# Expert gates in blocks of 48 tokens in place of 32

## The edit

The block of gates is 48 tokens: the gate array in DRAM has four blocks in place of six, each gate piece of one expert in a block is 48 words in place of 32, and a store is 3 MB in place of 2 MB. block_gates takes 6144 words in place of 4096, and the spare part behind it shrinks from 3072 to 1024 words, so that what follows stays where it was. The load of four tiles' gates brings the same bytes, in contiguous pieces of 768 bytes (4 x 48 words) in place of 512 (4 x 32).

```diff
-TB = 32
+TB = 48
 DENSE = 192
 OWN = T - DENSE
...
         big.start()
         block_gates = big.take(EXPERTS_SIDE, TB)
-        spare = big.take(6 * CHUNK)
+        spare = big.take(2 * CHUNK)
         u_slots = [None, big.take(D)]
```

## The computation

```python
def peer_ffn(h, wq, subkeys, u_tab, v_tab):
    ...
    best, pos = lax.top_k(cand, PEER_TOPK)
    eidx = jnp.take_along_axis(cidx, pos, axis=-1)
    gate = jax.nn.softmax(best, axis=-1).astype(h.dtype)
    ...
    def expert_block(args):
        hx, ex, gx = args
        act = jax.nn.gelu(jnp.einsum('td,tkd->tk', hx, u_tab[ex]))
        return jnp.einsum('tk,tkd->td', act * gx, v_tab[ex])
```

## The kernel as it stood

| What | Value |
|---|---|
| median of three runs | 3828.37 us |
| the profiled execution's own time | 3846.25 us |
| its span | 3844.5 us |
| share of the span: PE, DVE, ACT, POOL | 89%, 70%, 32%, 12% |
| first start of L2877, last start of L2881 (V pass) | 1522.6 us, 2130.7 us |
| gate stores (L2757), 2048 KB each | 6, from 1112.5 to 1358.3 us |
| their time to landing, lowest / median / highest | 8.4 / 9.5 / 11.0 us |
| gate loads (L2736), 384 KB each, median to landing | 32, 8.2 us |
| activation loads (L2735), 384 KB each, median to landing | 32, 6.5 us |
| ScalarE's copies into block_gates (L2935) | 48, median 1130 ns |
| stretch 1170 to 1270 us: busy PE, DVE, ACT | 93.11, 98.17, 49.15 us |
| the same: granted clock of TensorE, DMA share, GB/s | 0.98, 0.94, 353 |
| stretch 1530 to 2130 us: busy PE, DVE, ACT | 582.35, 481.35, 265.95 us |
| the same: granted clock of TensorE, DMA share, GB/s | 0.99, 0.95, 365 |

### One profiled run, no edit

How to read it: one execution, slowest core, us unless ns; L and a number is a source line. 1 busy time by engine, 2 the same in 40 slices (tenths; PEclk the granted TensorE clock), 3 DMA queues, 4 the chain that set the end, 5 groups by cost and what they waited for, 6 DMA issues and landing times. The chain is left out here.

```text
span 3844.5 us, 43044 instructions
## 1 busy us (share of the span) xinstructions
PE 3440.2 (89%) x17195; PEld 2708.1 (70%) x17195; DVE 2697.3 (70%) x3331; ACT 1246.8 (32%) x1339; POOL 451.0 (12%) x419
## 2 busy tenths in 40 slices
PE   7989878998899999999999799987988998999898
PEld 5756556798799998878777586576844776443576
DVE  6855778799999986778878646555446445795564
ACT  3323233334344534444444333213311101200333
POOL 0011111101111121232322000020000211000000
PEclk8888888999899999999999899998999999899899
DMA  9973477657799998999999453206552112553563
GB/s 361 379 240 123 127 268 283 238 197 272 272 335 350 355 360 304 382 367 376 378 376 370 163 196 101 77 6 209 189 185 93 29 44 61 150 152 121 190 231 142
DMA packets 294599, 870.08 MB, mean 226 GB/s; under 512 B 33584, under 2 KB 108436, under 8 KB 242432
## 3 DMA queue, kind: packets, MB, share of 16 engines
q1 hardware_dynamic: 257616, 670.64, 49.8%
q0 software_dynamic: 34320, 190.40, 13.1%
q10 hardware_dynamic: 2464, 6.29, 0.4%
HBM read 820.22 MB, written 46.38 MB: 225 GB/s over the span
## 5 line engine op out<-in xcount | busy, mean ns | idle before, releaser
L2899 ACT ACTIVATE expert_w_high<-expert_w 128x2048 fp32r<-128x2048 f32 x256 | 490.7, 1917 | 746.5 <-DMA expert_w<-in_peer_v_dram 300.1
L2807 PE MATMUL bank<-h_halves,expert_w_high 128*128 128x384 f32 x2048 | 628.4, 376 | 72.9 <-DVE expert_w_low L2476 72.0
L2476 DVE TENSOR_TENSOR expert_w_low<-expert_w,expert_w_high 128x2048 fp32r<-128x2048 f32 x256 | 585.1, 2286 | 148.9 <-ACT expert_w_high L2899 146.9
L294 DVE TENSOR_TENSOR weights_low<-weights,weights_high 128x1024 fp32r<-128x1024 f32 (+4 forms) x288 | 338.1, 1177 | 304.9 <-ACT weights_high L277 301.5
L2808 PE MATMUL bank<-h_halves,expert_w_low 128*128 128x192 f32 x2048 | 526.7, 257 | 0.0
L2807 PEld LDWEIGHTS bank<-h_halves,expert_w_high 128*128 128x128 f32 x2048 | 402.4, 196 | 85.7 <-DVE expert_w_low L2476 85.4
L277 ACT ACTIVATE weights_high<-weights 128x1024 fp32r<-128x1024 f32 (+4 forms) x288 | 293.6, 1022 | 475.4 <-PE bank L322 385.4
L2808 PEld LDWEIGHTS bank<-h_halves,expert_w_low 128*128 128x128 f32 x2048 | 409.1, 200 | 0.0
L2876 PE MATMUL bank<-expert_w_high,gated_acts_halves 128*128 128x512 f32 x512 | 203.0, 397 | 21.5 <-DVE expert_w_low L2476 21.4
L3154 PE MATMUL bank<-s_gates_w,x_rows 128*128 128x512 f32 x448 | 202.7, 613 | 0.1
L2878 PE MATMUL bank<-expert_w_high,gated_acts_halves 128*128 128x512 f32 x512 | 201.7, 394 | 0.0
(11 more groups left out here) (721 smaller groups left out, 6834.9 us busy)
## 6 DMA issues: line engine op xcount, KB each, us to landing
expert_w<-in_peer_u_dram SPq DMA_DIRECT2D x128, 1024.0 KB, 6.8
expert_w<-in_peer_v_dram SPq DMA_DIRECT2D x128, 1024.0 KB, 9.4
weights<-in_ada_w_dram SPq DMA_DIRECT2D x88, 512.0 KB, 9.2
weights<-in_w_out_dram SPq DMA_DIRECT2D x32, 1024.0 KB, 13.6
weights<-in_w_in_dram SPq DMA_DIRECT2D x32, 960.0 KB, 9.7
weights<-in_w_in_dram SPq DMA_DIRECT2D x32, 928.0 KB, 9.7
weights<-in_w_in_dram SPq DMA_DIRECT2D x56, 512.0 KB, 7.0
s_gates_w<-in_w_in_dram SPq DMA_DIRECT2D x56, 512.0 KB, 3.7
```

Of the source, the lines that this page charges most:

```text
L294: dve.tensor_tensor(self.low[:, u % self.UNITS_HELD, :, 0:n], self.buf[b][:, k:k + self.UNIT, 0:n], self.high[:, u % self.UNITS_HELD, :, 0 ...
L2476: dve.tensor_tensor(wl[:, n % RING, :], w_sb[:, n % RING, :], wh[:, n % RING, :], ALU.subtract).then_inc(wl_ready, 1)
L2807: pe.matmul(o[:, 0:2 * DENSE], uh[:, b, k, :], acts.both[:, k, :, 0:DENSE], start=(k == 0), stop=False)
L2899: act.activation(wh[:, n % RING, :], w_sb[:, n % RING, :], ACT.Copy).then_inc(wh_ready, 1)
```

## Measured

The kernel needs nearly the same time, 0.25% more.

The changed kernel takes 3841.07 us (median of six runs, 3839.36 to 3843.43) beside 3829.82 us for the kernel before on the same chip: a ratio of 1.0025, 95% interval 1.0014 to 1.0035. It is slower by 5 to 13 us.

A forecast was written before the change was run, and what follows sets the result against it. The prediction took VectorE to bound the U pass and PE, with gaps opened by DMA, the V pass. 3828.4 us less 8 for the V pass plus 1.5 for longer bursts gave about 3822 us, range 3809 to 3833.

The forecast's parts named there:

- What bounds the two passes: U pass: VectorE the limit, 98% busy; V pass: PE at 0.227 us per matmul, at most 27 us to be had.
- a burst delays the next weight tile: U pass: each longer gate store holds back the tile behind it some 3 us more.
- The price of the longer bursts: U pass: four stores of 3 MB in place of six of 2 MB, counted as 1 to 2 us lost.
- The gain of the V pass: V pass gate loads: 256 packets fewer in each of 32 loads, 13 us of DMA time, 8 us counted.
- price per packet: V pass DMA: estimated 26 ns per packet, beside 35 ns per KB, solved from two queues.
- ScalarE's wait for the longer store: U pass: ScalarE makes the same 48 copies, which may wait a little for the longer store; no size given.
- The way to the other side: 3 MB stores starve VectorE some 5 us per block, V pass gains only 3 us: about 3840 us; chance of slower 0.12.

## Looking back

### Why the prediction was wrong

The main cause of the loss: a gate store of 3 MB goes into SyncE's queue as one burst between two loads of U tiles, and what is transferred behind it comes so late that VectorE, the busiest engine there (98% busy from 1170 to 1270 us before), stands still. The three buffers of the ring of U tiles cover most of the lateness behind 2 MB and not that behind 3 MB. VectorE waited 22.4 us between 1080 and 1400 us in place of 10.3, and the U pass grew from 750.6 to 758.2 us. With the same 3 MB per block spread behind three tiles, from memory that needs no wait, the kernel took 1.0003 of before (0.9989 to 1.0017) and the U pass 750.4 us; whole behind one tile, from the same memory, 1.0037 (1.0020 to 1.0055) and 761.1 us.

Point by point:

- **What bounds the two passes: right.** VectorE and its supply of tiles in the U pass, PE in the V pass: its pitch stayed 0.227 us, and at most 27 us were to be had there.
- **That a burst delays the next weight tile, by some 3 us more when it is longer: right.** The tile behind a store landed 10.5 to 13.4 us after its issue with 2 MB and 15.3 to 16.2 us with 3 MB, by the means 3.7 us more. The Trainium skill says on its page "DMA: Bandwidth & Descriptors", under "Queues, rings and completion order", that on each DMA engine the descriptors of one issuing engine's ring are taken in order. By that rule the tile waits behind the store's 3 MB; the traces agree, as far as they show it: each of the four stores landed first, and the tile behind it 5 to 6.5 us later. The order in one queue is not the whole of it: one of the four long waits was for a gathered row on GpSimd's queue, which landed 14.5 us after its issue. How the lateness is shared between the order and the load on the DMA engines is not shown.
- **The price of the longer bursts, forecast as 1 to 2 us lost: this step failed.** The forecast took 3 us more for each of four bursts, 12 us, and then set two fewer bursts against it. The waits from which it started don't give so much back: 9.3 us over six bursts are 1.6 us each, 3 us for two, and the loss would be 9 us and not 1 to 2. Nor do the bursts cost alike: five of the six cost VectorE less than 1 us each in the trace of before (up to 2.0 us with only the loading half changed, whose stores are the same), and the last 8.8 us. Leaving out two that cost next to nothing gives next to nothing back. VectorE's waits grew by 12.1 us; the U pass grew by 7.6 us in this pair of traces, and by 10.7 us from the mean of the four kernels without such a burst to that of the four with one. With the storing half of the change alone the kernel took 1.0059 of before (1.0039 to 1.0078).
- **The gain of the V pass, forecast as 8 us: its price per packet was too high, the gain itself stays open.** The forecast solved 26 ns per packet from two queues of different kinds, which made 13 us of DMA time, and let PE see 8. The change itself is the better measure: the share of SyncE's queue in 16 engines' 590 us fell from 69.5% to 68.0%, 142 us of engine time, of which the 0.78 MB less in that window explain 27 (at 35 ns per KB, the forecast's own estimate), and 115 us over 7534 packets are 15 ns each. The kernels with one half changed give 13 to 14 ns in the same way. For 32 loads that is 8192 x 15 ns / 16, about 8 us of DMA time in place of 13. The pass itself took 2.0 us less in this pair of traces and PE's waits fell from 17.5 to 14.1 us, but with the storing half alone, whose loads are those of before, they were 12.8 us. The five traces with pieces of 768 B have V passes of 594.2 to 606.1 us, 600.3 in the mean, the three with 512 B 602.7 to 608.1, 604.6 in the mean. With the loading half of the change alone the kernel took 0.9993 of before (0.9975 to 1.0010), and a gain of 8 us lies inside that interval as well as none.
- **ScalarE's wait for the longer store, forecast as small: right.** With that wait taken away the kernel was still slower than before, 1.0037 (1.0020 to 1.0055).
- **The way to the other side was named and held unlikely, at 0.12.** It had VectorE starved by some 5 us once per block and 3 us gained in the V pass, and came to about 3840 us. Its own terms, 4 x 5 - 3, give 3845 us; that 3841.07 us was measured, so close to its figure, is luck. The direction was that of its first term: the new waits behind the first three blocks were 4.6, 3.6 and 2.3 us, and the fourth grew by 2.5.

What stays open: the storing half alone lost more than the full change (1.0039 to 1.0078 and 1.0014 to 1.0035 don't overlap), which would leave the loads a gain that their own run does not show beyond its interval.

### What to carry to other kernels

A bulk transfer put into the queue that feeds a ring of buffers costs little as long as the ring covers the lateness behind it, and most of what goes beyond: five stores of 2 MB cost less than 1 us each, and three of 3 MB 2.3 to 4.6 us each. So fewer, larger transfers are not a saving in themselves: count what one burst does to the tile behind it, take the slack from the waits that present bursts leave (up to 2 us behind 2 MB here: at the edge), and spread a large one behind several tiles. A rule of slack alone doesn't explain all of it: eight stores of 1.5 MB were faster still, 0.9979 of before (0.9965 to 0.9992), with no smaller waits of VectorE. And where two profiled executions disagree with the medians, compare the stretch that the change touches, not the spans.

### What the runs showed of the hardware

Going from pieces of 512 B to 768 B in a load from DRAM, for the same 384 KB, left the median landing at 8.2 us and saved about 15 ns of engine time per packet, where the forecast had 26. The Trainium skill gives 512 B on the page "DMA: Bandwidth & Descriptors", under "Specifications", as the smallest transfer for line rate; with 8.2 us in both kernels the trace agrees that little is to be won above it.

The loss behind the last store of gates is the largest in every kernel that stores a block at one place: 7.9 us with 1.5 MB, 7.8 and 8.8 us with 2 MB and 10.6 to 13.1 us with 3 MB, beside 6.2 us at most behind the others. So most of it is not the length of the burst. VectorE made its last gate row at 1347 us in the kernel before, has less to do for each tile from there on and reaches the missing one sooner. And SyncE holds the tile back ahead of the store: in the kernel before its buffer was free at 1354.39 us, but SyncE waited for the block's last copy and issued the load at 1358.66 us, 4.3 us later (4.5 us in the changed kernel). What each of the two is worth was not tried.
